# The first four modulation tiles as one-column fp32 matmuls, half rows, and moved modulation sums

## The chip, the cores and the metric

One Trainium2 chip, all 8 cores. Each core computes 128 of the 1024 output tokens from 640 tokens of input (512 of the past and its own 128), and no core waits for another. The metric is the device time in microseconds of the slowest core. The engines are PE (TensorE), DVE (VectorE), ACT (ScalarE), POOL (GpSimd) and SP (SyncE, which here only issues DMAs).

## The reference

One layer of a streaming encoder. What matters here is its beginning: nine vectors of modulation from `c`, and the first feed-forward block, which needs shift and scale of `mod0` before its first product.

```python
mod = (jax.nn.silu(c) @ w_ada[l] + b_ada[l]).reshape(B, N_SUB, 3, D_MODEL)
shift, scale, gate = mod[:, :, 0], mod[:, :, 1], mod[:, :, 2]
h = adaln_pre(x, g_norm[l, 0], shift[:, 0], scale[:, 0])      # rms_norm(x, g) * (1 + scale) + shift
x = x + FFN_RES * (1.0 + gate[:, 0])[:, None, :] * swiglu(h, w_ffn1_in[l], w_ffn1_out[l])
...                                                           # mixer with mod1, second feed-forward with mod2
x = rms_norm(x, g_final[l])
```

`D_MODEL` is 1024, the feed-forward width 2816. All data is float32.

## The kernel before

Every fp32 product with wide operands is made of three matmuls on operands that are split into a high and a low part: ACT casts the high part (`split_hi` for weights, line 676; `first_row` for activations, 712), DVE or POOL subtracts it to get the low part (`split_lo`, 1001; `first_low`, 1055), and `product` on PE (1467) multiplies high by high, high by low and low by high. Weights come as pieces of 512 KB into four `raw` slots (`load_chunk`, 503); a piece of the first block is two blocks of 128x512.

The modulation is 72 columns of 128 values. For each, a tile of `w_ada` (128x1024, 512 KB) is loaded (`load_ada`), and DVE multiplies it by a row of silu(c) that stands on all partitions and sums it (`ada_sum`, 1010). `ADA` gives the order: 16 tiles first, scale and shift of row 0, row 4, row 1, row 5 and so on (`K_ORDER`), then the rest. The first 16 have six slots, two in `ada_ring` and four in space that weights take later (slots 2 and 3 in the last weight slots of `w_hi` and `w_lo`, blocks 8 and 9); SP issues their loads. Later tiles have the two ring slots, ACT issues their loads (755), and the table `ADA_AT` says after which weight block DVE sums them.

The opening goes so. Five token tiles (128x1024) are squared by ACT, scaled by DVE and POOL and transposed by PE (1553), and DVE and ACT copy the two halves of the turned tile into `h_f` (`token_rows`, 1044 and 690). Then, row by row (a row is 128 features by 640 tokens): ACT applies scale and shift to the row and casts its two halves, DVE makes the low parts, and PE multiplies. A unit `first_units(i, j)` is row `K_ORDER[i]` times the weights of half tile j: two token halves of three matmuls each. There are 8 rows by 4 half tiles, 32 units; they make the gate and up halves of the hidden tiles G = 0 and 1. All engines run their instructions in the order of the program. Between the transposes and the units PE has `keep_warm`: four or five transposes of the identity into an unused bank behind a semaphore (1539), whose result nobody reads.

Then come hidden tiles G = 2 and 3, plain like the first two (96 matmuls each), the first down stage (8 tiles m, their sum added to x by DVE, 1193), and tiles from G = 4 on, which multiply seven combined operands instead of eight. Four of those, t1 to t4, are window sums of `h_f`, made by POOL (587) and DVE (1172) from the eighth row on, cast by ACT (816) and given low parts by DVE (1176) at the end of G = 2. PE may start G = 2 when the hidden product of G = 0 is made (`hid_done`): ACT's Silu (788), then DVE's product (1132). In the down stage it may go on to the third tile when the product of G = 3 is made.

Of the kernel before, what the change touches and what calls it, by code (L numbers as in the profile page):

```python
# [117 lines left out]
POOL_LOW = {MO + RING} | {down2_chunk(c) for c in range(NC2)}  # L118
RAW = 4
# [28 lines left out]
ADA_START = 2 * KD  # L148


ADA_AT = [UNIT[2] + 2, UNIT[2] + 3] + [UNIT[3] + i for i in (0, 1, 2)]
# [8 lines left out]
ADA_AT = dict(zip(ADA_AT, range(ADA_START, len(ADA))))  # L160
assert len(ADA_AT) == len(ADA) - ADA_START
# [11 lines left out]
def build(nc, xw, xt, w_ada, small, rows, weights, bias_rows, mask, out):  # L173
# [123 lines left out]
    with ctx:  # L297
# [8 lines left out]
        tok_in = [sem(f"tok_in{t}") for t in range(TT)]  # L306
        x_in = sem("x_in")
# [107 lines left out]

        def hi_of(n):

            return hi_done, n + 1

        def lo_of(n):  # L420

            d = sum(m in POOL_LOW for m in range(n + 1))
            return (lo_pool, d) if n in POOL_LOW else (lo_dve, n + 1 - d)

# [64 lines left out]
        def _(sp):  # L489
# [178 lines left out]
        def _(act):  # L668
# [31 lines left out]
            def first_row(i):  # L700
# [45 lines left out]
            split_hi(8)  # L746
            split_hi(9)

# [8 lines left out]
            def next_ada(n):  # L757

                if n in ADA_AT and ADA_AT[n] > ADA_START:
                    load_ada(ADA_AT[n] + 1)  # L760
# [8 lines left out]
            load_ada(ADA_START)  # L769
            load_ada(ADA_START + 1)  # L770
# [10 lines left out]
            for p in range(NP):  # L781
                for g in range(PARTS[p]):
                    G, b = PART0[p] + g, UNIT[PART0[p] + g]
                    if G < PLAIN:
# [3 lines left out]
                        nc.scalar.activation(halves(sil[G % 2][:]), both(up_pair(G)), ACT.Silu).then_inc(silu_done, 1)  # L788
                        for n in range(b, b + 4):
# [193 lines left out]
        def _(dve):  # L983
# [29 lines left out]

            def later_ada(n):

                if n in ADA_AT:
                    ada_sum(ADA_AT[n])

# [77 lines left out]
            ada_sum(0)  # L1096
            token_rows(4)
            ada_sum(1)
            split_lo(0)
            split_lo(1)  # L1100
            first_low(0)
            ada_sum(2)
            ada_sum(3)
            for i in range(1, KD):
                if i < 4:
                    split_lo(2 * i)
                    split_lo(2 * i + 1)
                if i < KD - 1:
                    ada_sum(2 * i + 2)
                first_low(i)  # L1110
                if i < KD - 1:
                    ada_sum(2 * i + 3)
            split_lo(8)
            split_lo(9)

            for p in range(NP):
                for g in range(PARTS[p]):
# [67 lines left out]
                if p == NP - 1:  # L1185
                    break
                for m in range(KD):
# [274 lines left out]
        def _(pe):  # L1462
# [38 lines left out]
            def plain_unit(n, j, k):  # L1501

                w = [part(t, n + k // KH, k % KH * P, P) for t in (w_hi, w_lo)]
                for e in range(2):
# [489 lines left out]
```

## Time and profile before

| | us |
|---|---|
| median of 3 runs (lowest 713.64) | 714.08 |
| the profiled execution | 713.7 |
| span of its slowest core (core 3), which the rows show | 711.9 |
| spans of the eight cores | 708.5 to 711.9 |
| PE busy in the span | 676.8 (95%) |
| DVE / ACT / POOL busy | 586.3 / 333.8 / 258.8 |

Times of rows are microseconds from the start of the span. A row of an engine in time gives the start, the duration, the engine, the line, the operation with what it writes and reads, and the count of like instructions that are merged; in brackets stands the time that the engine stood idle before, and what released it. Matmuls are pipelined, so durations overlap, and the distance of two starts tells the pace.

### The profile page before, as it was taken

What the parts mean: (1) busy time and instruction counts of PE and PEld (TensorE: products, weight loads), DVE (VectorE), ACT (ScalarE), POOL (GpSimd) and SP (SyncE); (2) the same over time, 40 slices, a digit from 0 to 9 for tenths busy, and PEclk for the clock granted to TensorE, in tenths of its full rate; (3) what the DMA queues carried; (4) which work ended last, traced back from release to release, by engine and by line L of the source; (5) the groups of instructions that cost most, each with busy time, mean ns of one, the idle gap of its engine ahead of it and who ended that gap; (6) DMA issues with size and microseconds to landing.
All of it is one profiled execution on the core that took longest, in us unless ns stands there. A gap on an engine that the chain in (4) does not pass through costs nothing.

```text
span 711.9 us, 10802 instructions; the slowest of 8 cores (708.5 to 711.9 us)
## 1 busy us (share of the span) xinstructions
PE 676.8 (95%) x4144; PEld 631.3 (89%) x4144; DVE 586.3 (82%) x771; ACT 333.8 (47%) x532; POOL 258.8 (36%) x165
## 2 busy tenths in 40 slices
PE   4699989999999999999999999999999988999995
PEld 3599989999999999999999999998888777787873
DVE  4987987999688988899868997678536798999986
ACT  5555422445213542245421444255525555988772
POOL 1006513562334515175233451341006643143342
PEclk9999999999999999999999999999999999999998
DMA  8999456236543454524544437239733549999990
GB/s 241 320 325 303 143 147 204 93 95 215 165 148 119 178 178 148 178 90 157 192 156 134 159 123 229 96 77 308 220 104 107 170 146 310 340 317 319 337 311 30
DMA packets 37923, 135.83 MB, mean 191 GB/s; under 512 B 4433, under 2 KB 4945, under 8 KB 37744
## 3 DMA queue, kind: packets, MB, share of 16 engines
q1 hardware_dynamic: 29520, 105.25, 46.1%
q10 hardware_dynamic: 8064, 29.36, 13.0%
q8 instruction: 33, 0.54, 0.3%
q0 software_dynamic: 288, 0.52, 0.2%
q14 instruction: 18, 0.15, 0.1%
HBM read 134.08 MB, written 0.52 MB: 189 GB/s over the span
## 4 chain that ended last, share of the span: by engine, by line
PE 74%; DVE 15%; issue 4%; DMA 3%; ACT 3%; POOL 1%; SPq 0%; ACTq 0%; POOLq 0%; DVEq 0%
PE pair L1467 70%; DVE w_lo L1001 6%; DMA raw<-weights 1%; DVE ada L1010 1%; DVE op_lo L1176 1%; DVE ada_ring L1010 1%; DMA x_tok<-xt 1%; PE pair L1782 1%; ACT w_hi L676 1%; PE pair L1750 1%; DVE op_lo L1055 1%; ACT h_f L708 1%; PE pair L1775 1%; DVE op_f L1172 1%; DMA ada_ring<-w_ada 1%
## 5 line engine op out<-in xcount | busy, mean ns | idle before, releaser
L1001 DVE TENSOR_TENSOR w_lo<-raw,w_hi 128x512 fp32r<-128x512 f32 (+1 forms) x200 | 231.2, 1174 | 46.9 <-ACT w_hi L676 46.3
L676 ACT CAST w_hi<-raw 128x512 fp32r<-128x512 f32 (+1 forms) x212 | 171.0, 819 | 148.1 <-PE pair L1467 114.6
L1467 PE MATMUL pair<-op_hi,w_hi 128*128 128x320 f32 x600 | 186.3, 310 | 4.9 <-DVE b_lo L1055 2.3
L1467 PE MATMUL pair<-op_hi,w_lo 128*128 128x320 f32 x600 | 185.6, 309 | 0.0
L1467 PE MATMUL pair<-op_lo,w_hi 128*128 128x320 f32 x600 | 185.6, 309 | 0.0
L1467 PEld LDWEIGHTS pair<-op_hi,w_hi 128*128 128x128 f32 x600 | 112.7, 188 | 6.4 <-DVE b_lo L1055 2.8
L1467 PE MATMUL pair<-hid_hi,w_hi 128*128 128x320 f32 (+2 forms) x352 | 109.9, 312 | 3.6 <-DVE sil L1132 2.5
L1467 PEld LDWEIGHTS pair<-op_lo,w_hi 128*128 128x128 f32 x600 | 112.8, 188 | 0.0
L1467 PEld LDWEIGHTS pair<-op_hi,w_lo 128*128 128x128 f32 x600 | 112.8, 188 | 0.0
L1467 PE MATMUL pair<-hid_hi,w_lo 128*128 128x320 f32 (+2 forms) x352 | 109.5, 311 | 0.0
L1467 PE MATMUL pair<-hid_lo,w_hi 128*128 128x320 f32 (+2 forms) x352 | 109.5, 311 | 0.0
L603 POOL TENSOR_TENSOR wsum<-raw 128x512 f32<-128x512 f32 x36 | 62.9, 1746 | 108.2 <-DVE w_lo L1001 90.7
L1010 DVE CUSTOM_DVE_ANT_0 ada_ring<-ada_ring,s_row,sm 128x1024 f32<-128x1024 f32 x62 | 86.8, 1399 | 8.6 <-DMA ada_ring<-w_ada 8.6
L676 ACT CAST w_hi<-wsum 128x512 fp32r<-128x512 f32 x72 | 44.6, 622 | 95.7 <-PE pair L1467 79.2
L1467 PE MATMUL pair<-w_hi,h_hi 128*128 128x512 f32 x216 | 85.9, 398 | 1.2 <-DVE w_lo L1001 0.7
L1467 PE MATMUL pair<-w_hi,h_lo 128*128 128x512 f32 x216 | 84.3, 390 | 0.0
L1467 PE MATMUL pair<-w_lo,h_hi 128*128 128x512 f32 x216 | 84.2, 390 | 0.0
L1001 DVE TENSOR_TENSOR w_lo<-wsum,w_hi 128x512 fp32r<-128x512 f32 x72 | 75.2, 1051 | 0.4 <-ACT w_hi L676 0.4
L1467 PEld LDWEIGHTS pair<-hid_hi,w_hi 128*128 128x128 f32 x352 | 66.8, 190 | 4.3 <-DVE sil L1132 2.8
L1467 PEld LDWEIGHTS pair<-hid_hi,w_lo 128*128 128x128 f32 x352 | 66.8, 190 | 0.0
L1467 PEld LDWEIGHTS pair<-hid_lo,w_hi 128*128 128x128 f32 x352 | 66.7, 190 | 0.0
L616 POOL TENSOR_TENSOR hid_lo<-sil,hid_hi 128x640 fp32r<-128x640 f32 x17 | 31.4, 1848 | 87.7 <-ACT hid_hi L779 87.7
(189 smaller groups left out, 912.1 us busy)
## 6 DMA issues: line engine op xcount, KB each, us to landing
raw<-weights SPq DMA_DIRECT2D x164, 512.0 KB, 7.6
ada_ring<-w_ada ACTq DMA_DIRECT2D x56, 512.0 KB, 4.8
ada<-w_ada SPq DMA_DIRECT2D x10, 512.0 KB, 11.0
ada_ring<-w_ada SPq DMA_DIRECT2D x6, 512.0 KB, 10.8
x_tok<-xt SPq DMA_DIRECT2D x5, 512.0 KB, 8.5
x<-xw SPq DMA_DIRECT2D x4, 640.0 KB, 13.0
bias<-bias_rows SPq DMA_DIRECT2D x8, 320.0 KB, 7.1
row<-rows SPq DMA_DIRECT2D x1, 1536.0 KB, 15.2
```

The lines of the kernel that those rows point to most:

```text
L603: nc.gpsimd.tensor_tensor(dst, x0, x1, f).then_inc(wsum_done, 1)
L616: nc.gpsimd.tensor_tensor(hid_lo[g][:], sil[G % 2][:], hid_hi[g][:].bitcast(F32), ALU.subtract).then_inc(hid_ready, 1)
L676: nc.scalar.copy(block_part(w_hi, n, 0, width(n)), source(n)).then_inc(hi_done, 1)
L708: nc.scalar.activation(row, row, ACT.Identity, bias=mcol(0, SHIFT, k), scale=mcol(0, SCALE, k))\
L1001: nc.vector.tensor_tensor(lo, source(n), hi.bitcast(F32), ALU.subtract).then_inc(lo_dve, 1)
L1010: nc.vector.tensor_tensor_reduce(out=w, in0=w, in1=s_row[:], scale=factor, scalar=sm[:, SM_BADA + f:SM_BADA + f + 1], op0=ALU.mult, op1=AL ...
L1055: nc.vector.tensor_tensor(lo, hf(K_ORDER[i], e), hi.bitcast(F32), ALU.subtract).then_inc(op_ready, 1)
L1172: nc.vector.tensor_tensor(dst, a, c, ALU.subtract).then_inc(t_dve, 1)
L1176: nc.vector.tensor_tensor(op(op_lo, name, 0, OPW), op(op_f, name, 0, OPW), op(op_hi, name, 0, OPW).bitcast(F32), ALU.subtract).then_inc(t_ ...
L1467: mm = nc.tensor.matmul(dst, a, b, start=first and i == 0, stop=read_between or (last and i == 2), skip_group_check=read_between)
L1750: return nc.tensor.matmul(pair[score_pair(h)][:, e * BANK:e * BANK + HALF], q_t[r, h // 2 * P:(h // 2 + 1) * P], k_sb[r, a:a + HALF], star ...
L1775: mm = nc.tensor.transpose(pair[P_PAIR][:, t * P:(t + 1) * P], s_buf[h % 2][:, t * P:(t + 1) * P], ident[:])
```

## The change

- **Columns.** The first four modulation tiles (scale and shift of rows 0 and 4) are no longer summed by DVE. The host lays these tiles out turned, PE multiplies each by the eight columns of silu(c) in eight fp32 matmuls with one moving column (`mod_column`), and DVE scales the 128x1 result out of PSUM (`ada_column`). Columns 0 and 1 stand ahead of the transposes of token tile 4, columns 2 and 3 behind the first unit. Of seven groups of fillers five go, and the other two get other conditions and counts: 33 identity transposes become 8.
- **Half rows.** Row 0 is modulated, cast and multiplied in two halves of 320 tokens; PE waits for the second half between them.
- **Order.** ACT and DVE get the casts, low parts and sums of the opening in another order, and PE takes units (0,2) and (1,2) ahead of row 1. On ACT, token 4 is squared and copied earlier.
- **Moved sums and loads.** Tiles 16 and 17 are summed at the end of DVE's opening instead of during G = 2, and SP loads them between weight pieces; piece 3 is loaded ahead of tiles 6 and 7, x two pieces later. Later sums move up by two places in the table, and one place in G = 3 less holds a sum. ACT's first load is tile 18, behind the sum of tile 16; its second stands behind the first Silu.
- **Low parts of t1 to t4.** Two stay at the end of G = 2 and two move to the first down stage, ahead of its first and behind its third residual.

```diff
+OPENING = (0, 1, 2, 3)
...
-ADA_AT = [UNIT[2] + 2, UNIT[2] + 3] + [UNIT[3] + i for i in (0, 1, 2)]
+ADA_EARLY = ADA_START + 2
+ADA_MM = 4
+ADA_AT = [UNIT[2] + 2, UNIT[2] + 3, UNIT[3]]
...
-ADA_AT = dict(zip(ADA_AT, range(ADA_START, len(ADA))))
+ADA_AT = dict(zip(ADA_AT, range(ADA_EARLY, len(ADA))))
...
@@ SP: order of loads @@
+            load_chunk(3)
             for t in range(ADA_SLOTS, ADA_START):
                 load_ada(t)
-                if t == ADA_SLOTS + 1:
-                    load_chunk(3)
             for c in range(4, FC + PIECES - MX):
-                if c == 6:
+                if c in (5, 6):
+                    t = ADA_START + c - 5
+                    sp.wait_ge(*ada_of(range(t % ADA_RING, ADA_START, ADA_SLOTS)[-1]))
+                    w, (loaded_sem, _) = ada_slot(t)
+                    sp.dma_start(w, w_ada[ADA[t]]).then_inc(loaded_sem, 16)
+                if c == 8:
                     sp.wait_ge(tok_mm, 2 * TT)
...
@@ ACT: first_row, order of the opening, loads of later tiles @@
                 if i == 0:
                     act.wait_ge(rows_dve, TT)
+                    act.wait_ge(*mod_of(0, SCALE, k))
+                    act.wait_ge(*mod_of(0, SHIFT, k))
+                    for e in range(2):
+                        nc.scalar.activation(hf(k, e), hf(k, e), ACT.Identity, bias=mcol(0, SHIFT, k),
+                                             scale=mcol(0, SCALE, k)).then_inc(half_row if e == 0 else hf_done, 1)
+                        act.wait_ge(half_row if e == 0 else hf_done, 1)
+                        nc.scalar.copy(h_operand(k, e)[0], hf(k, e)).then_inc(op_hi_done, 1)
+                    return
...
             token_rows(1)
+            token_square(4)
             token_rows(2)
-            token_square(4)
             token_rows(3)
+            token_rows(4)
             split_hi(0)
+            first_row(0)
             split_hi(1)
-            token_rows(4)
-            for i in range(KD):
-                if 1 <= i <= 3:
-                    split_hi(2 * i)
-                    split_hi(2 * i + 1)
+            first_row(1)
+            split_hi(2)
+            split_hi(3)
+            split_hi(4)
+            split_hi(5)
+            first_row(2)
+            split_hi(6)
+            split_hi(7)
+            for i in range(3, KD - 1):
                 first_row(i)
+            act.wait_ge(*ada_of(ADA_START - 2))
             split_hi(8)
             split_hi(9)
+            first_row(KD - 1)
...
-            load_ada(ADA_START)
-            load_ada(ADA_START + 1)
+            load_ada(ADA_EARLY)
...
                         nc.scalar.activation(halves(sil[G % 2][:]), both(up_pair(G)), ACT.Silu).then_inc(silu_done, 1)
+                        if G == 0:
+                            load_ada(ADA_EARLY + 1)
...
@@ DVE: columns, order of the opening, low parts of the window sums @@
+            def ada_column(t):
+                f = ADA[t]
+                (sub, part), k = divmod(f // KD, 3), f % KD
+                factor = sm[:, SM_GN + sub * KD + k:SM_GN + sub * KD + k + 1] if part == SCALE else 1.0
+                dve.wait_ge(mod_mm, t + 1)
+                nc.vector.tensor_scalar(mod[:, f:f + 1], bank[4 + t % 2][:, 0:1], factor,
+                                        sm[:, SM_BADA + f:SM_BADA + f + 1], ALU.mult, ALU.add).then_inc(ada_done, 1)
...
+            def low_t(i):
+                name = ("t2", "t3", "t1", "t4")[i]
+                dve.wait_ge(t_hi_done, i + 1)
+                nc.vector.tensor_tensor(op(op_lo, name, 0, OPW), op(op_f, name, 0, OPW), op(op_hi, name, 0, OPW).bitcast(F32),
+                                        ALU.subtract).then_inc(t_ready, 1)
...
-            ada_sum(0)
+            ada_column(0)
+            ada_column(1)
             token_rows(4)
-            ada_sum(1)
             split_lo(0)
+            first_low(0)
             split_lo(1)
-            first_low(0)
-            ada_sum(2)
-            ada_sum(3)
-            for i in range(1, KD):
-                if i < 4:
-                    split_lo(2 * i)
-                    split_lo(2 * i + 1)
-                if i < KD - 1:
-                    ada_sum(2 * i + 2)
+            ada_column(2)
+            ada_column(3)
+            first_low(1)
+            split_lo(2)
+            split_lo(3)
+            ada_sum(4)
+            ada_sum(5)
+            split_lo(4)
+            split_lo(5)
+            ada_sum(6)
+            first_low(2)
+            ada_sum(7)
+            split_lo(6)
+            split_lo(7)
+            for i in range(3, KD - 1):
+                ada_sum(2 * i + 2)
                 first_low(i)
-                if i < KD - 1:
-                    ada_sum(2 * i + 3)
+                ada_sum(2 * i + 3)
+            dve.wait_ge(*ada_of(ADA_START - 1))
             split_lo(8)
             split_lo(9)
+            first_low(KD - 1)
+            ada_sum(ADA_START)
+            ada_sum(ADA_START + 1)
...
                     if G == 2:
-                        for i, name in enumerate(("t2", "t3", "t1", "t4")):
-                            dve.wait_ge(t_hi_done, i + 1)
-                            nc.vector.tensor_tensor(op(op_lo, name, 0, OPW), op(op_f, name, 0, OPW),
-                                                    op(op_hi, name, 0, OPW).bitcast(F32), ALU.subtract).then_inc(t_ready, 1)
+                        low_t(0)
+                        low_t(1)
...
+                if p == 0:
+                    low_t(2)
                 for m in range(KD):
...
+                    if p == 0 and m == 2:
+                        low_t(3)
...
@@ PE: columns in place of fillers, order of the opening @@
+                    if opening and e:
+                        pe.wait_ge(op_ready, 2)
...
+            def mod_column(t):
+                w, ready = ada_slot(t)
+                pe.wait_ge(*ready)
+                if t >= 2:
+                    pe.wait_ge(*ada_of(t - 2))
+                for k in range(KD):
+                    mm = nc.tensor.matmul(bank[4 + t % 2][:, 0:1], w[:, k * P:(k + 1) * P], sm[:, SM_C + k:SM_C + k + 1],
+                                          start=k == 0, stop=k == KD - 1)
+                mm.then_inc(mod_mm, 1)
...
                     pe.wait_ge(rows_dve, 3)
                     pe.wait_ge(rows_act, 3)
-                    keep_warm(tok_sq_done, TT, 5)
+                    mod_column(0)
+                    mod_column(1)
...
-            keep_warm(rows_dve, TT, 4)
-            keep_warm(*ada_of(1), 5)
-            keep_warm(hf_done, 1, 4)
+            keep_warm(half_row, 1, 4)
...
-            for i, j in ((0, 0), (1, 0), (0, 1), (1, 1), (2, 0), (2, 1), (0, 2), (1, 2), (2, 2), (3, 0), (3, 1), (3, 2),
-                         (0, 3), (1, 3), (2, 3), (3, 3)):
+            for i, j in ((0, 0), (1, 0), (0, 1), (1, 1), (0, 2), (1, 2), (2, 0), (2, 1), (2, 2), (0, 3), (1, 3), (2, 3),
+                         (3, 0), (3, 1), (3, 2), (3, 3)):
                 first_units(i, j)
-                if i + j == 0:
-                    keep_warm(*ada_of(2), 5)
-                    keep_warm(*ada_of(3), 5)
-                    keep_warm(hf_done, 2, 5)
+                if (i, j) == (0, 0):
+                    mod_column(2)
+                    mod_column(3)
+                    keep_warm(hf_done, 2, 4)
...
@@ host: layout of the first four tiles @@
+    w_ada = g["w_ada"][0].T.reshape(9 * KD, P, D).copy()
+    for f in ADA[:ADA_MM]:
+        w_ada[f] = w_ada[f].reshape(P, KD, P).transpose(2, 1, 0).reshape(P, D)
```

## Rows read from the trace of the kernel before

**Rows 1.** Chain that ended last, shares of the span by engine
```profile
PE 74%; DVE 15%; issue 4%; DMA 3%; ACT 3%; POOL 1%; SPq 0%; ACTq 0%; POOLq 0%; DVEq 0%
```

**Rows 2.** PE in time: start, duration, engine, line, operation, count [idle before <-releaser]
```profile
16.72 0.77 PE L1539 MATMUL pair<-ident 128*128 128x128 f32 x5
...
18.20 1.09 PE L1553 MATMUL pair<-ident,x_tok 128*128 128x128 f32 x8 [0.71 <-DVE x_tok L1039]
...
23.72 0.60 PE L1467 MATMUL pair<-op_hi,w_hi 128*128 128x320 f32 x1 [0.76 <-DVE b_lo L1055]
...
29.46 0.42 PE L1467 MATMUL pair<-op_hi,w_hi 128*128 128x320 f32 x1 [1.35 <-DVE op_lo L1055]
...
33.95 0.41 PE L1467 MATMUL pair<-op_hi,w_hi 128*128 128x320 f32 x1 [1.57 <-DVE b_lo L1055]
...
58.88 0.41 PE L1467 MATMUL pair<-op_hi,w_hi 128*128 128x320 f32 x1
```

**Rows 3.** PE in time, after the fourth plain tile
```profile
95.12 0.41 PE L1467 MATMUL pair<-hid_hi,w_hi 128*128 128x320 f32 x1 [2.54 <-DVE sil L1132]
```

**Rows 4.** PE in time: first transposes, then the statistics products
```profile
3.44 1.94 PE L1532 MATMUL pair<-ident,sm 128*128 128x128 f32 x8 [3.44 <-ACT sm L728]
...
464.06 0.83 PE L1490 MATMUL pair<-ones,acc 128*128 128x1 f32 x6
464.75 0.81 PE L1494 MATMUL pair<-ones,sq 128*128 128x1 f32 x6
```

**Rows 5.** DVE in time, opening to first down stage
```profile
21.13 1.29 DVE L1001 TENSOR_TENSOR w_lo<-raw,w_hi 128x512 fp32r<-128x512 f32 x2
...
22.77 0.49 DVE L1055 TENSOR_TENSOR op_lo<-h_f,op_hi 128x320 fp32r<-128x320 f32 x1 [0.35 <-ACT op_hi L712]
...
23.58 1.34 DVE L1010 CUSTOM_DVE_ANT_0 ada<-ada,s_row,sm 128x1024 f32<-128x1024 f32 x1
...
24.85 1.28 DVE L1010 CUSTOM_DVE_ANT_0 ada<-ada,s_row,sm 128x1024 f32<-128x1024 f32 x1
...
52.35 1.88 DVE L1055 TENSOR_TENSOR op_lo<-h_f,op_hi 128x320 fp32r<-128x320 f32 x2 [1.85 <-ACT op_hi L712]
...
79.89 9.72 DVE L1176 TENSOR_TENSOR op_lo<-op_f,op_hi 128x1280 fp32r<-128x1280 f32 x4 [0.58 <-ACT op_hi L816]
...
107.74 2.31 DVE L1010 CUSTOM_DVE_ANT_0 ada_ring<-ada_ring,s_row,sm 128x1024 f32<-128x1024 f32 x1
...
124.20 1.28 DVE L1010 CUSTOM_DVE_ANT_0 ada_ring<-ada_ring,s_row,sm 128x1024 f32<-128x1024 f32 x1 [4.24 <-DMA ada_ring<-w_ada]
```

**Rows 6.** ACT and its DMA issues (ACTq) in time, opening
```profile
19.41 1.15 ACT L676 CAST w_hi<-raw 128x512 fp32r<-128x512 f32 x2 [2.17 <-DMA raw<-weights]
...
21.32 0.92 ACT L708 ACTIVATE h_f<-h_f,mod 128x640 f32<-128x640 f32 x1 [0.29 <-DVE mod L1010]
...
27.18 0.82 ACT L712 CAST op_hi<-h_f 128x320 fp32r<-128x320 f32 x2
...
51.87 4.46 ACTq L755 DMA_DIRECT2D ada_ring<-w_ada  x1
...
56.38 0.77 ACTq L755 DMA_DIRECT2D ada_ring<-w_ada  x1
...
57.19 0.71 ACT L788 ACTIVATE sil<-pair 128x640 f32<-128x640 f32 x1 [3.46 <-PE pair L1467]
```

**Rows 7.** Stretches: length, busy by engine, granted clock, DMA share, GB/s
```profile
25.00:30.00 5.00, 3.65 (x21) 3.37 (x20) 5.00 (x9) 2.88 (x5) 0.00 (x0) 0.78 1.02 321
...
95.00:100.00 5.00, 4.79 (x20) 4.54 (x21) 3.29 (x6) 1.04 (x2) 0.00 (x0) 0.66 1.03 250
```

**Rows 8.** POOL in time, the first window sum
```profile
51.91 0.89 POOL L587 TENSOR_TENSOR op_f<-h_f 128x320 f32<-128x320 f32 x1 [34.55 <-ACT h_f L708]
```

**Rows 9.** DMA queues from 51 to 57: packets, MB, share of 16 engines
```profile
q1 hardware_dynamic: 398, 1.78, 94.8%
q14 instruction: 1, 0.01, 0.7%
```

More of the change, by code:

```diff
@@ L159 @@
 LATE_ADA = {UNIT[G] + 1 for G in range(PLAIN, KF)}
-ADA_AT = dict(zip(ADA_AT, range(ADA_START, len(ADA))))
-assert len(ADA_AT) == len(ADA) - ADA_START
+ADA_AT = dict(zip(ADA_AT, range(ADA_EARLY, len(ADA))))
+assert len(ADA_AT) == len(ADA) - ADA_EARLY
 ADA_RING, ADA_SLOTS = 2, 6
@@ L306, in build @@
         tok_in = [sem(f"tok_in{t}") for t in range(TT)]
+        half_row, mod_mm = sem("half_row"), sem("mod_mm")
         x_in = sem("x_in")
@@ L414, in last_piece, with turn_of @@
             return max(b, UNIT[G] + 6) if G >= PLAIN and b < UNIT[G] + 7 else b
+        def turn_of(n):
+            return OPENING[n] if n < len(OPENING) else n
         def hi_of(n):
-            return hi_done, n + 1
+            return hi_done, turn_of(n) + 1
         def lo_of(n):
             d = sum(m in POOL_LOW for m in range(n + 1))
-            return (lo_pool, d) if n in POOL_LOW else (lo_dve, n + 1 - d)
+            return (lo_pool, d) if n in POOL_LOW else (lo_dve, turn_of(n) + 1 - d)
         def ada_of(t):
@@ L757, in next_ada @@
             def next_ada(n):
-                if n in ADA_AT and ADA_AT[n] > ADA_START:
+                if n in ADA_AT and ADA_AT[n] > ADA_EARLY:
                     load_ada(ADA_AT[n] + 1)
@@ L1499, in half_bank, with plain_unit @@
                 return pair[j][:, e * BANK:e * BANK + HALF]
-            def plain_unit(n, j, k):
+            def plain_unit(n, j, k, opening=False):
                 w = [part(t, n + k // KH, k % KH * P, P) for t in (w_hi, w_lo)]
                 for e in range(2):
+                    if opening and e:
+                        pe.wait_ge(op_ready, 2)
                     hi, lo = h_operand(k, e)
@@ L1538, in keep_warm @@
                 for k in range(count):
-                    nc.tensor.transpose(pair[2][:, k * P:(k + 1) * P], ident[:], ident[:])
+                    nc.tensor.transpose(pair[1][:, k * P:(k + 1) * P], ident[:], ident[:])
+            def mod_column(t):
[7 more added lines that the diff above has]
+                mm.then_inc(mod_mm, 1)
             for t in range(TT):
@@ L1556, in _ @@
                         mm.then_inc(tok_mm, 1)
-            keep_warm(rows_dve, TT, 4)
-            keep_warm(*ada_of(1), 5)
-            keep_warm(hf_done, 1, 4)
+            keep_warm(half_row, 1, 4)
             def first_units(i, j):
-                pe.wait_ge(op_ready, 2 * i + 2)
+                pe.wait_ge(op_ready, 2 * i + (1 if i + j == 0 else 2))
                 if i < 2:
                     pe.wait_ge(*lo_of(2 * j + i))
-                mm = plain_unit(2 * j, j, K_ORDER[i])
+                mm = plain_unit(2 * j, j, K_ORDER[i], i + j == 0)
                 if i == KD - 1:
                     mm.then_inc(chunk_done, 2)
-            for i, j in ((0, 0), (1, 0), (0, 1), (1, 1), (2, 0), (2, 1), (0, 2), (1, 2), (2, 2), (3, 0), (3, 1), (3, 2),
-                         (0, 3), (1, 3), (2, 3), (3, 3)):
+            for i, j in ((0, 0), (1, 0), (0, 1), (1, 1), (0, 2), (1, 2), (2, 0), (2, 1), (2, 2), (0, 3), (1, 3), (2, 3),
+                         (3, 0), (3, 1), (3, 2), (3, 3)):
                 first_units(i, j)
-                if i + j == 0:
-                    keep_warm(*ada_of(2), 5)
-                    keep_warm(*ada_of(3), 5)
-                    keep_warm(hf_done, 2, 5)
+                if (i, j) == (0, 0):
+                    mod_column(2)
+                    mod_column(3)
+                    keep_warm(hf_done, 2, 4)
             for i in range(4, KD):
@@ L1963 @@
     bias_ext = np.pad(g["rel_bias"][0][:, :2 * MAX_REL], ((0, 0), (T + P - 1 - 2 * MAX_REL, 0)), mode="edge")
+    w_ada = g["w_ada"][0].T.reshape(9 * KD, P, D).copy()
+    for f in ADA[:ADA_MM]:
+        w_ada[f] = w_ada[f].reshape(P, KD, P).transpose(2, 1, 0).reshape(P, D)
     shared = {
-        "w_ada": g["w_ada"][0].T.reshape(9 * KD, P, D),
+        "w_ada": w_ada,
         "rows": np.concatenate([g["w_conv"][0].reshape(-1), g["b_conv"][0], g["g_attn_out"][0], g["g_conv_out"][0],
```

## The prediction, made blind

> **What bounds the kernel now.** I read the chain that ended last first: 74% of it is PE and 15% DVE [rows 1], so the time falls only where PE's matmuls start earlier or stop waiting. The busy time in short stretches and PE's own sequence then show where PE stands still near the edits. In the opening PE finishes the transposes of token tile 4 at about 19.3, starts the first unit (six matmuls) at 23.72, the second only at 29.46, waits once more, and from 33.95 runs without a hole [rows 2]. Between 33.95 and 58.88 it does 28 of the 32 opening units, 168 matmuls in 24.9 us, which is 0.148 each and 0.89 per unit. What it waits for before that are the modulation sums, 1.25 us each on DVE, which is busy all the time from 23.58 on [rows 5]. Meanwhile the DMA engines are full (share 1.02 at 321 GB/s in 25 to 30) [rows 7]. The second place is the end of the fourth plain tile: PE's matmul at 95.12 comes after 2.54 us of standing still and is released by DVE's hidden product [rows 3], with four DVE subtractions of 128x1280 ahead of it, 9.72 us together [rows 5]; the granted clock is 0.66 in the stretch after the hole [rows 7].
>
> All times below are positions in the span of the profiled core, and "after" is the same core with the change.
>
> **Price of a column.** The nearest rows are the statistics products, fp32 with 128x1 moving: three products give six records, and the six of one place start at 464.06, those of the next at 464.75, 0.115 each [rows 4]. A modulation column is eight such products, 16 records, so 1.8 us. From below: one record per product, 0.9 us. From above: the first transposes, eight in 1.94 us [rows 4], 0.24 per record, 3.9 us. I take 1.8, from the row with the same operation. For true FP32 the Trainium skill (FP8 and Floating Point Precision, section TensorE Precision Notes) counts four passes through the array. These rows show two records per product, and by four of this length a column would be 3.6 us. On DVE each of the four columns replaces a sum of 1.25 us by an operation on 128x1.
>
> **First unit.** Columns 0 and 1 stand where five fillers start at 16.72 and have the same releaser, token rows 2 copied out; they run to 20.3. Token tile 4 is behind them in PE's queue, so its transposes come at 20.3 to 21.4 instead of 18.20 to 19.29: 2.1 us later [rows 2]. Behind that: ACT's copy of the turned rows, priced as a 128x512 cast (1.15 for two), to 22.0; the cast of weight block 0, now behind that copy, to 22.5; half a row of modulation at half of 0.92, its cast at half of 0.82, DVE's low part 0.49, with about 0.05 at each hand-over: 24.0 against 23.72 [rows 2, 5, 6]. So half rows give back what the columns cost. The second half has one activation and one cast more and its three matmuls end at 25.3.
>
> **Second unit.** Only then do columns 2 and 3 run: 25.3 to 28.9. DVE's two small operations to 29.3, row 1 on ACT (0.92, two casts 0.82) and DVE's low part of the second half (0.49): PE starts (1,0) at 31.7 against 29.46. In this time DVE idles, since its next sums are ordered behind the low part of row 1; before, it did sums and low parts here without a hole [rows 5]. That idle time, about 5 us, eats the four sums that were saved.
>
> **Rest of the opening.** On ACT the casts of blocks 2 and 3 are now behind row 1: 32.2. DVE then has, in order: low parts of blocks 2, 3 to 32.8; sums 4, 5 to 35.3; low parts of 4, 5 (0.6 each) to 36.5; sum 6 to 37.75; low part of row 2 (0.8) to 38.55. PE has six units done at 37.8 and starts (2,0) at 38.6, where before it was at 33.95 with four done: 26 units of 0.89 are left, 38.6 + 23.1 = 61.7. DVE's side: from 38.55 nine sums (11.3), four low parts of blocks (2.4), four of rows (3.2) and about 1 us of waits for ACT's casts: 56.4. Row 7's low part meets POOL's window sums as before, 1.88 for the pair against 0.49 for one [rows 5, 8]: 58.3, plus four units, 61.8. Both limits agree; the opening ends at 61.8 against 58.8.
>
> **The loads.** SP now sends weight piece 3 ahead of tiles 6 and 7, tiles 16 and 17 between pieces 4, 5 and 6, and x two pieces later. I cost these at nothing: a tile is 512 KB, 1.6 us at 321 GB/s, so tile 17, issued once sum 13 frees its slot at about 51, lands near 56, ahead of its use at 60; x is wanted only when the first down tiles are finished, after 95 [rows 3]. If that cover were gone, each late tile would cost its 1.6 us.
>
> **First hidden product: a new wait.** ACT's first DMA issue of the run takes 4.46 us before, 51.87 to 56.33, the next one 0.77; ACT's first Silu follows at 57.19 and PE's next tile 1.69 later at 58.88 with hardly a hole, since PE was still at its opening units [rows 2, 6]. In that stretch the data queue holds the engines at 94.8% and one packet of instructions is fetched [rows 9], which fits an issue held up by code that waits behind data. After the change the same first issue (tile 18) stands on ACT ahead of that Silu and waits for sum 16. Sum 16 comes behind row 7's low part, at 58.3, beside POOL's sums: 2.31, as a sum beside POOL took [rows 5, 8] (1.25 without, the lower bound): 60.6. Issue to 65.1, Silu and hidden product 1.7: PE goes on at 66.7, 4.9 us after it ran dry, against 58.88 before: 7.8 later.
>
> **Fourth tile.** Two of the four 128x1280 subtractions (2.43 each) and one sum (1.25) leave DVE's path to the hidden product: 6.1 us earlier against its stage, where PE waited 2.54 [rows 3, 5]. The hole goes away: -2.5. The two subtractions move to the first down stage, where DVE waits 4.24 us for a tile at 120 [rows 5]; without that cover 2.4 to 4.9 would fall on the residuals, of which PE needs the first only three tiles later. The half-clock stretch behind that hole goes too, but the hole at 62 is longer than that one, so I expect the clock to fall there instead and set the two off.
>
> **Sum.** +7.8 - 2.5 = +5.3 on a span of 711.9, with 1.8 around it (713.7 for the profiled execution): 719.0. The median of the three runs, 714.08, is 0.4 above the profiled execution, which is less than what the steps leave open, so I keep 719. I forecast a small loss, inside 2%.
>
> **Rivals.**
> *The first issue is short.* If ACT's issue takes 0.77 as the second one did, ACT is free at 61.4 and sum 17 (2.3) is late next, to 62.9, then the product: PE goes on at 63.8. 4.9 - 2.5 = +2.4: 716. For it: only the first issue of the run is long. Against it: it is still the first, and the queue is as full.
> *Cheap columns, ending faster.* At 0.9 us per column four columns cost 3.6 less on the path: the opening ends at 58.2, sum 16 at 57.0 and PE goes on at 63.1, which is 4.2 - 2.5 = +1.7: 715.5. This becomes a gain from the point where PE goes on before 61.4. With a short issue as well, sum 17 ends at 59.3 and PE goes on at 60.2: 1.3 - 2.5 = -1.2, and about 1.7 more if no stretch at half clock follows, 711. For it: nothing here shows what bounds the pace of such short products. Against it: those statistics rows are back to back and give 0.115.
> *Slow columns through the clock.* With some twenty fillers fewer between 19 and 29 the granted clock, 0.78 in 25 to 30 already [rows 7], may be at its lower level through columns 2 and 3: up to 2.1 more for each if the record doubles, +4.2: 723.
> *Four record pairs per product.* 3.6 per column, the first two ahead of the first unit, the others ahead of the second: +7.2 on the forecast, 726, slower by 1.7%, and beyond 2% from about 4.2 us per column on. The page on precision, above, counts so; the statistics rows show half of it.
>
> **How the numbers follow.** Forecast 0.48 (own range 716 to 721.5); short issue 0.17; cheap columns 0.14; clock 0.10; four pairs 0.06; anything else 0.05. The range from 711 to 723.5 leaves out about 0.1 on the slow side and under 0.1 on the fast one. Faster by over 2% (below 699.8) needs a gain that none of the cases has: 0.01; slower by over 2% (above 728.4) 0.03; within 2%, about what a measurement of this kernel can tell from no change, 0.96.
>
> **What would show it.** Right: 16 records of 0.11 per column; token 4's transposes near 20.3; first unit near 24, second near 31.7; DVE idle between 25.4 and 30.8; an ACT issue of over 4 us just ahead of the first Silu; a PE hole of some 5 us near 62 and none near 92. Wrong: (1,0) ahead of 29.5, or the plain tiles continuing without a hole; both together mean that the kernel gained.

## The result, and the profile after

The changed kernel takes 727.71 us (median, 725.85 to 729.82) where the kernel before takes 713.46 beside it on the same chip: a ratio of 1.0204, interval 1.0184 to 1.0223. That is +14.3 us where +5.3 was forecast, above the upper end of the range (723.5).

| | before | after |
|---|---|---|
| profiled execution, us | 713.7 | 728.9 |
| spans of the eight cores, us | 708.5 to 711.9 | 716.3 to 727.1 |
| mean granted clock of the cores | 0.990 to 0.995 | 0.970 to 0.981 |
| PE busy, us (slowest core) | 676.8 | 694.0 |

The rows after are of core 6, the slowest. The shares by engine of the chain that ended last, against [rows 1]:

```profile
PE 83%; DVE 9%; issue 3%; ACT 2%; DMA 1%; POOL 1%; SPq 0%; POOLq 0%; ACTq 0%
```

PE's share rises and DVE's falls, and PE is busy 17 us longer although 25 identity transposes left it: it works more slowly. PE in time, against [rows 2, 3] (start, duration, engine, line, operation, count, idle before and releaser):

```profile
16.25 5.61 PE L1608 MATMUL pair<-sm,ada_ring 128*128 128x1 f32 x32
21.72 1.95 PE L1625 MATMUL pair<-ident,x_tok 128*128 128x128 f32 x8
...
26.43 0.63 PE L1525 MATMUL pair<-op_hi,w_hi 128*128 128x320 f32 x1
...
28.44 6.82 PE L1608 MATMUL pair<-sm,ada 128*128 128x1 f32 x32
36.58 1.12 PE L1599 MATMUL pair<-ident 128*128 128x128 f32 x4 [1.33 <-ACT h_f L728]
38.00 0.63 PE L1525 MATMUL pair<-op_hi,w_hi 128*128 128x320 f32 x1 [0.30 <-DVE op_lo L1100]
...
69.52 0.41 PE L1525 MATMUL pair<-op_hi,w_hi 128*128 128x320 f32 x1 [0.60 <-DVE sil L1188]
...
107.18 0.64 PE L1525 MATMUL pair<-hid_hi,w_hi 128*128 128x320 f32 x1 [3.96 <-DVE sil L1188]
...
144.07 0.60 PE L1525 MATMUL pair<-op_hi,w_hi 128*128 128x320 f32 x1 [2.17 <-issue]
```

Columns 0 and 1 take 5.4 us, columns 2 and 3 6.8. Token 4's transposes take 1.95 where [rows 2] have 1.09. The first unit starts at 26.43, the second at 38.00 (before 29.46). PE goes on after the first hidden product with 0.60 of idling. Ahead of the third down tile it idles 3.96 us (before 2.54 [rows 3]), and a hole of 2.17 stands in the first combined tile, G = 4. What PE's columns run at is in the stretches (busy by PE, PEld, DVE, ACT, POOL, then granted clock, DMA share, GB/s), against [rows 7]:

```profile
20.00:25.00 5.00, 3.67 (x17) 3.27 (x17) 1.07 (x3) 1.30 (x3) 0.00 (x0) 0.50 0.99 314
25.00:30.00 5.00, 4.59 (x18) 4.01 (x19) 2.21 (x4) 2.35 (x5) 0.00 (x0) 0.50 0.96 345
30.00:35.00 5.00, 5.00 (x25) 5.00 (x25) 0.28 (x1) 0.00 (x0) 0.00 (x0) 0.50 0.51 175
35.00:40.00 5.00, 3.37 (x13) 2.89 (x13) 3.17 (x6) 3.82 (x7) 0.00 (x0) 0.50 0.41 132
...
105.00:110.00 5.00, 2.82 (x10) 2.82 (x11) 5.00 (x6) 0.72 (x1) 0.84 (x1) 0.65 0.33 105
```

The granted clock is at the lower level, 1.2 GHz, from 17.8 on, in the middle of columns 0 and 1, to 41.7. It is there even from 30 to 35, where PE is busy all the time with columns. Before, 25 to 30 had 0.78 [rows 7]. Two more things stand in these lines: DVE and ACT do almost nothing from 30 to 35, and the DMA engines, which were full before, are half empty. DVE in time, against [rows 5]:

```profile
31.88 0.28 DVE L1049 TENSOR_SCALAR mod<-pair,sm 128x1 f32<-128x1 f32 x1 [3.74 <-PE pair L1608]
35.30 0.22 DVE L1049 TENSOR_SCALAR mod<-pair,sm 128x1 f32<-128x1 f32 x1 [3.14 <-PE pair L1608]
37.05 0.89 DVE L1100 TENSOR_TENSOR op_lo<-h_f,op_hi 128x320 fp32r<-128x320 f32 x2 [1.54 <-ACT op_hi L732]
...
83.67 1.29 DVE L1030 TENSOR_TENSOR w_lo<-raw,w_hi 128x512 fp32r<-128x512 f32 x2 [6.23 <-ACT w_hi L688]
...
96.08 4.71 DVE L1061 TENSOR_TENSOR op_lo<-op_f,op_hi 128x1280 fp32r<-128x1280 f32 x2 [0.58 <-ACT op_hi L845]
...
108.98 1.48 DVE L1061 TENSOR_TENSOR op_lo<-op_f,op_hi 128x1280 fp32r<-128x1280 f32 x1
...
124.28 1.48 DVE L1061 TENSOR_TENSOR op_lo<-op_f,op_hi 128x1280 fp32r<-128x1280 f32 x1
```

ACT and its DMA issues, against [rows 6], with SP's DMA issues in a fence of their own:

```profile
66.94 0.38 ACTq L783 DMA_DIRECT2D ada_ring<-w_ada  x1
67.37 0.71 ACT L815 ACTIVATE sil<-pair 128x640 f32<-128x640 f32 x1 [3.91 <-PE pair L1525]
...
83.02 1.14 ACT L688 CAST w_hi<-raw 128x512 fp32r<-128x512 f32 x2 [9.39 <-DMA raw<-weights]
```

```profile
32.19 9.86 SPq L517 DMA_DIRECT2D ada<-w_ada  x4
44.20 2.34 SPq L517 DMA_DIRECT2D ada_ring<-w_ada  x2
...
59.52 2.86 SPq L539 DMA_DIRECT2D x<-xw  x4
62.94 22.38 SPq L511 DMA_DIRECT2D raw<-weights  x5
```

SP issues in the order of the program. The load that stands next for a slot of column 2 waits for that column to be read, until 32.19, and everything behind it waits along: x goes out at 59.5, the next weight pieces only from 62.9. ACT waits 9.39 us for the first of these, which lands at 83.00 behind the last part of x (80.67), and the low parts of DVE wait behind ACT. That chain, not the subtractions alone, now ends ahead of the third down tile.

All experiments below ran on two other chips, where most cores have a granted clock of 0.81 in the last 100 us. The kernel before takes 722.9 us on the one (two low parts moved, no columns, fillers among columns, the first run with x later) and 722.3 on the other (all the rest), so the runs are compared as ratios to the kernel before on the same chip. The ratios leave out executions in which one die had a lower clock than the other and the time was longer. This table has the medians over the eight cores, read from each trace, in us: start of the first and second unit, PE going on after the first hidden product, third down tile, longest idling of PE around that tile, longest idling around the first combined tiles (120 to 150), and time at half clock from 14 to 70.

| kernel | ratio | unit 1 | unit 2 | going on | 3rd down tile | hole there | hole at G = 4 | half clock |
|---|---|---|---|---|---|---|---|---|
| before (first chip) | 1 | 23.5 | 29.2 | 59.5 | 94.8 | 2.1 | 0.1 | 3.4 |
| after (first chip) | 1.0204 | 25.6 | 37.1 | 68.7 | 104.8 | 2.6 | 1.7 | 20.5 |
| after, again | 1.0174 | 25.3 | 36.8 | 68.4 | 103.5 | 1.7 | 1.3 | 20.5 |
| no columns | 1.0051 | 22.5 | 29.2 | 60.7 | 96.0 | 1.7 | 2.3 | 3.4 |
| no columns, x later | 1.0021 | 22.5 | 29.2 | 60.7 | 94.3 | 0 | 2.2 | 3.4 |
| after, x later | 1.0140 | 25.8 | 37.4 | 68.9 | 102.4 | 0 | 2.9 | 20.5 |
| columns alone | 1.0090 | 24.8 | 33.2 | 62.9 | 98.1 | 1.7 | 0.4 | 13.7 |
| idle columns | 1.0066 | 25.3 | 31.3 | 61.0 | 95.6 | 0.9 | 0.1 | 10.2 |
| after, fillers kept | 1.0141 | 25.0 | 34.4 | 65.8 | 100.9 | 1.7 | 2.5 | 10.2 |
| fillers among columns | about 1.020 | 25.8 | 38.1 | 69.6 | 105.7 | 2.0 | 2.6 | 20.5 |
| two low parts moved | 1.0003 | 23.2 | 29.0 | 58.8 | 92.3 | 0 | 2.1 | 0 |
| both ahead of 1st residual | 0.9974 | 23.2 | 28.9 | 58.8 | 92.3 | 0 | 0.5 | 1.7 |
| the same and half rows | 0.9987 | 22.8 | 29.6 | 58.9 | 92.4 | 0 | 1.4 | 0 |

### The profile page after: what moved, and what is told of

The parts are those of the page before. It is cut to its first block, busy times and chain, and to the rows that moved or that the text cites. A ratio compares the mean times of both kernels' runs of the same rounds, so it can differ in the third digit from the quotient of the medians.

```text
span 727.1 us, 10881 instructions; the slowest of 8 cores (716.3 to 727.1 us)
## 1 busy us (share of the span) xinstructions
PE 694.0 (95%) x4183; PEld 649.3 (89%) x4183; DVE 580.7 (80%) x767; ACT 333.3 (46%) x533; POOL 258.8 (36%) x165
## 4 chain that ended last, share of the span: by engine, by line
PE 83%; DVE 9%; issue 3%; ACT 2%; DMA 1%; POOL 1%; SPq 0%; POOLq 0%; ACTq 0%
PE pair L1525 77%; DVE w_lo L1030 3%; PE pair L1608 2%; DMA x_tok<-xt 1%; DVE ada_ring L1039 1%; PE pair L1852 1%; DVE ada L1039 1%; DVE op_lo L1100 1%; PE pair L1820 1%; DVE op_lo L1061 1%; ACT h_f L728 1%; ACT w_hi L688 1%; PE pair L1930 1%; PE pair L1845 1%; POOL w_lo L584 0%
## 5 line engine op out<-in xcount | busy, mean ns | idle before, releaser
L615 POOL TENSOR_TENSOR wsum<-raw 128x512 f32<-128x512 f32 x36 | 62.1, 1725 | 100.9 <-DVE w_lo L1030 85.0
L1030 DVE TENSOR_TENSOR w_lo<-wsum,w_hi 128x512 fp32r<-128x512 f32 x72 | 71.2, 995 | 0.9 <-ACT w_hi L688 0.9
## 6 DMA issues: line engine op xcount, KB each, us to landing
row<-rows SPq DMA_DIRECT2D x1, 1536.0 KB, 14.3
```

The costliest lines, as they stand in the source:

```text
L615: nc.gpsimd.tensor_tensor(dst, x0, x1, f).then_inc(wsum_done, 1)
L1030: nc.vector.tensor_tensor(lo, source(n), hi.bitcast(F32), ALU.subtract).then_inc(lo_dve, 1)
```

## The experiments

### The moved low parts alone

The theory after the result: the columns lower PE's clock and hold up the opening, and loads and order cost the rest. The first pair takes the parts of the change that have nothing to do with the columns. The kernel before with two of the four low parts moved as in the change:

```diff
                     if G == 2:
-                        for i, name in enumerate(("t2", "t3", "t1", "t4")): ...
+                        low_t(0)
+                        low_t(1)
...
+                if p == 0:
+                    low_t(2)
                 for m in range(KD):
...
+                    if p == 0 and m == 2:
+                        low_t(3)
```

> The kernel before with one part of the change alone: two of the four 128x1280 subtractions moved from the end of G = 2 to the first down stage. If DVE's lateness makes the hole of 2.5 us ahead of the third down tile, the hole and the stretch at half clock behind it go: 709 to 711.5 against 713.5. Rival: the hidden product of G = 3 waits for something else (a weight piece, ACT), then the hole stays and the time is 713.5 within 1.

Measured: 1.0003, interval 0.9993 to 1.0013. The hole ahead of the third down tile is gone, so that step of the prediction holds by itself; the gain in time that was expected of it isn't there. On all eight cores a new hole of 0.9 to 3.8 us stands at G = 4 (core 3, PE in time):

```profile
127.67 0.39 PE L1476 MATMUL pair<-op_hi,w_hi 128*128 128x320 f32 x1 [3.01 <-issue]
```

PE goes on 0.1 us behind DVE's product of 127.09, and DVE comes to G = 4 late. In DVE's time on the same core the subtraction behind the third residual takes 2.58 us beside POOL, and the wait for a tile that was named as its cover is still 4.11 us long (4.24 in [rows 5]):

```profile
105.70 2.58 DVE L1023 TENSOR_TENSOR op_lo<-op_f,op_hi 128x1280 fp32r<-128x1280 f32 x1
...
112.19 1.28 DVE L1010 CUSTOM_DVE_ANT_0 ada_ring<-ada_ring,s_row,sm 128x1024 f32<-128x1024 f32 x1
...
121.89 1.28 DVE L1010 CUSTOM_DVE_ANT_0 ada_ring<-ada_ring,s_row,sm 128x1024 f32<-128x1024 f32 x1 [4.11 <-DMA ada_ring<-w_ada]
...
127.09 0.48 DVE L1132 TENSOR_TENSOR ub<-pair,u 128x320 f32<-128x320 f32 x1
```

```profile
113.51 0.33 ACTq L755 DMA_DIRECT2D ada_ring<-w_ada  x1
```

ACT issues that tile's load at 113.51, right behind the sum that ends at 113.47 and frees the slot, and it lands at 121.87, 8.4 us later; before, the same load went out at 115.60 and landed at 124.18, 8.6 later. So a subtraction ahead of that sum moves the load, and the wait moves along instead of absorbing it.

Then both ahead of the first residual, where DVE waits for PE anyhow (`low_t(2)` and `low_t(3)` ahead of the loop over m):

> The kernel before with two of the four 128x1280 subtractions moved behind the hidden product of the fourth tile, both ahead of the first residual (in the change the second of them stands behind the third residual, where DVE's residuals set the pace). If that second one is what gives the gain of 3.8 us at the third down tile back by the tile after the down stage: 0.995 to 0.998 of before. Rival: the gain is lost elsewhere, 0.999 to 1.001 as with the one move alone.

Measured: 0.9974, interval 0.9962 to 0.9986, as expected: 1.9 us faster than before, and more than that faster than the change. Of the 2.5 us by which the third down tile comes earlier (92.3 for 94.8; the 3.8 of the expectation is too much) most is kept. The pair costs 2.88 us on core 3, 1.44 each, and the hole at G = 4 falls from 2.1 to 0.5:

```profile
95.44 2.88 DVE L1023 TENSOR_TENSOR op_lo<-op_f,op_hi 128x1280 fp32r<-128x1280 f32 x2
```

### Without the columns

The changed kernel with DVE's sums and the old fillers in place of the four columns; order, half rows, loads and moved low parts stay:

```diff
-            ada_column(0)
-            ada_column(1)
+            ada_sum(0)
             token_rows(4)
+            ada_sum(1)
...
-                    mod_column(0)
-                    mod_column(1)
+                    keep_warm(tok_sq_done, TT, 5)
```

> The change without its columns: DVE sums tiles 0 to 3 again and PE has the fillers of before at their places; half rows, the new order on DVE, ACT, SP and PE and the moved sums stay. Theory 1 (the columns and the clock that falls under them cost the time): the granted clock in 20 to 40 is about that of before, the second unit starts near 30, and the time is 709 to 714. Theory 2 (the new order of loads, casts and sums costs it): 720 or more.

Measured: 1.0051, interval 1.0036 to 1.0066. The second unit is at 29.2 again and the half clock at 3.4 us, as the first theory had them, but the time lies between the two theories (up to 1.001, and from 1.009 on). The columns, with the fillers that they replaced, carry 1.0174 / 1.0051 = 1.012, about 8.8 of the loss of 12.6 us, and order, loads and low parts the other 0.5%. The two kernels with x later, below, give 1.012 as well, both on one chip. The hole ahead of the third down tile is still there (core 3):

```profile
96.59 0.41 PE L1525 MATMUL pair<-hid_hi,w_hi 128*128 128x320 f32 x1 [1.69 <-DVE sil L1188]
```

The changed kernel as it is, once more:

> The changed kernel itself once more, to stand beside the others of this call on the same chip. 1.018 to 1.022 of before; second unit near 37, a hole of 2 to 5 us ahead of the third down tile.

Measured: 1.0174, interval 1.0140 to 1.0208, a little under the expectation; the second unit is at 36.8, the hole 1.7 us at the median.

### The loads of x

The changed kernel with x four weight pieces later:

```diff
-                if c == 8:
+                if c == 12:
```

> The change with the four loads of x issued four weight pieces later still (behind piece 11). Theory 3 (the hole ahead of the third down tile, 4.0 us and a longer stretch at half clock, comes from weight piece 8, which lands at 83 behind x and holds ACT for 9.4 us and DVE behind it): piece 8 lands near 71, the hole goes, 720 to 724 against 727.7. Rival: DVE is late for its own work, the hole stays, 727 within 1.

Measured: 1.0183, interval 1.0113 to 1.0252. The hole ahead of the third down tile is 0 on every core, so the late pieces behind x made it. But the time, with a wide interval, doesn't show the gain that was expected. So once more, beside the same edit on the kernel without columns:

> The changed kernel without columns (DVE's sums and the old fillers, 1.0051), and x loaded four weight pieces later. Theory (what remained there is the hole ahead of the third down tile, from weight pieces that land behind x): hole of 1.8 gone, ratio 1.0015 to 1.004. Rival (the new order of casts, sums and low parts costs it): ratio 1.0045 to 1.007 whether the hole goes or not.

> The changed kernel with x loaded four weight pieces later, once more, beside the same without columns. Theory (the hole ahead of the third down tile goes, but the opening's loss of about 8 us stays): ratio 1.010 to 1.0145, against 1.0174 of the changed kernel itself on this chip. Rival (what the hole gives is lost again by the first tiles of G = 4, as with one moved subtraction alone): ratio 1.0155 to 1.019.

Measured: without columns 1.0021 (1.0011 to 1.0032) against 1.0051 (1.0036 to 1.0066, on the other chip) with x early: 0.3%, 2.2 us, that the place of x cost. The hole is gone and the third tile 1.7 us earlier (94.3 for 96.0); at G = 4 a hole of 2.2 us stays, about what it was with x early (2.3). With the columns 1.0140 (1.0101 to 1.0178): the hole is gone again, but the interval reaches that of the change itself, so what it gives in time there isn't settled. What remains without columns and with x late, 0.2%, is by elimination order, half rows and the low part behind the third residual.

### The columns by themselves

Is it the short matmuls that lower the clock, or the fillers that are missing? Three kernels. The change with one identity transpose behind every second product of a column:

```diff
                 for k in range(KD):
                     mm = nc.tensor.matmul(bank[4 + t % 2][:, 0:1], ...)
+                    if k % 2:
+                        nc.tensor.transpose(pair[1][:, k * P:(k + 1) * P], ident[:], ident[:])
```

> The change with one transpose of the identity behind every second product of a column, 16 in all. Theory 1: the granted clock stays at 1.00 through the columns, a column takes 16 x 0.115 + 4 x 0.14 = 2.4 us instead of 2.7 to 3.4, the second unit starts about 4 us earlier, and the time is 722 to 725 against 727.7. Rival: the columns are slow by themselves, the transposes only add about 0.6 to 0.9 each column, and the time is 729 to 732.

Measured: 738.0 and 736.8 us against a median of 722.7, about 1.020, without an interval: missed, as 725 against the 713.5 of the first chip would be 1.016. On core 1 the clock falls within the first columns, transposes or not: four records take 0.50 us at 20.71, then 0.85.

```profile
20.71 0.50 PE L1608 MATMUL pair<-sm,ada_ring 128*128 128x1 f32 x4
21.08 0.31 PE L1613 MATMUL pair<-ident 128*128 128x128 f32 x1
21.22 0.59 PE L1608 MATMUL pair<-sm,ada_ring 128*128 128x1 f32 x4
21.68 0.45 PE L1613 MATMUL pair<-ident 128*128 128x128 f32 x1
21.92 0.85 PE L1608 MATMUL pair<-sm,ada_ring 128*128 128x1 f32 x4
```

The change with all old groups of fillers kept around the columns:

> The change with the fillers of before put back around the columns, at the old conditions. Theory 1a (the granted clock falls because the columns take the place of the matmuls, whatever fillers stand near them): half clock from about 20 to 41 as in the change, second unit at 37 to 39, 1.018 to 1.025 of before. Theory 1b (it falls because the fillers are gone): the clock is held as before, columns 1.8 us each, second unit at 31 to 33, 1.008 to 1.013.

Measured: 1.0141, interval 1.0110 to 1.0172, between the two theories, and not clearly apart from the change in time. Half clock falls from 20.5 to 10.2 us and the second unit comes at 34.4 instead of 36.8. So the columns bring the clock down even with the fillers around them, and without the fillers it stays down longer. And the kernel before with four columns that nobody reads (products of constants), in place of 15 fillers, DVE's sums kept:

```diff
-                    keep_warm(tok_sq_done, TT, 5)
+                    pe.wait_ge(tok_sq_done, TT)
+                    idle_column(0)
+                    idle_column(1)
```

> The kernel before with four idle columns (eight fp32 matmuls of the identity with one moving column each, results unused) on PE: two in place of the five fillers ahead of token tile 4, two in place of two groups of five fillers behind the first unit. DVE still makes all sums, so nothing waits for the columns but PE itself; the output is the reference's. Theory 1a: granted clock at half for most of 20 to 35, each column 2.3 to 3.4 us, the first unit 4 to 6 us later, the second 3 to 5 later, 1.004 to 1.008 of before. Rival (price without the clock): columns 1.8 us each, first unit 2.5 to 3 later, second unit at most 1 later, 1.000 to 1.002.

Measured: 1.0066, interval 1.0042 to 1.0089, within the range of the first theory, though its details are not all met: at the median the two units are 1.8 and 2.0 us late. The cores fall into two groups. On five the clock comes back to 1.00 between the pairs (half clock 6.8 to 10.2 us in all, second unit at 30.2 to 31.3); on cores 1, 5 and 7 it stays down from the first pair to past 40 (20.5 to 23.9, second unit at 35.4 to 38.0). On core 3 a pair takes 3.6 us at full clock, and the transposes right behind it are at half clock (1.93 for eight, against 1.09 in [rows 2]):

```profile
15.82 3.73 PE L1544 MATMUL pair<-ones,ident 128*128 128x1 f32 x32
19.41 1.93 PE L1560 MATMUL pair<-ident,x_tok 128*128 128x128 f32 x8
```

At last the real columns alone, in the order of the kernel before, whole rows, old loads, and the fillers that were not replaced kept:

> The kernel before with the four columns alone: ahead of the transposes of token tile 4 and behind the first unit, in place of 15 fillers, and DVE's four first sums replaced by the operations on 128x1; its order, whole rows, loads and remaining fillers as before. Theory (the columns lower PE's granted clock and delay token tile 4, which costs more than the four sums of 1.25 us save): half clock for 12 to 20 us of the first 60, second unit at 31 to 34 against 29.2, ratio 1.003 to 1.009. Rival (the columns are a gain and order and loads are the loss): second unit at 26 to 28.5, ratio 0.994 to 0.999.

Measured: 1.0090, interval 1.0062 to 1.0117, as the theory had it. The second unit comes at 33.2, so the four sums that DVE is spared are worth less than what PE pays. On core 3 both pairs run at full clock, at 1.8 a column as forecast, and still the second unit is some 4 us late: the clock falls right behind each pair, and columns 2 and 3 stand between the first unit and row 1:

```profile
16.45 3.78 PE L1559 MATMUL pair<-sm,ada_ring 128*128 128x1 f32 x32
20.10 1.95 PE L1576 MATMUL pair<-ident,x_tok 128*128 128x128 f32 x8
...
25.94 3.63 PE L1559 MATMUL pair<-sm,ada 128*128 128x1 f32 x32
30.89 1.33 PE L1550 MATMUL pair<-ident 128*128 128x128 f32 x5 [1.32 <-ACT h_f L710]
33.15 0.63 PE L1478 MATMUL pair<-op_hi,w_hi 128*128 128x320 f32 x1 [0.93 <-DVE op_lo L1066]
```

### Half rows alone

The kernel with both low parts ahead of the first residual (0.9974), and the half rows as well:

> The kernel with both moved subtractions ahead of the first residual (0.9974), and the half rows of row 0 as well, nothing else. Theory (the first unit starts 0.4 to 0.9 us earlier, but the second waits for the sums as before): second unit within 0.5 us of 29.0, ratio 0.996 to 0.9985. Rival (the earlier unit is kept to the end): 0.7 us or more below, ratio 0.9935 to 0.9965.

Measured: 0.9987, interval 0.9976 to 0.9998: no gain, and a little outside the expectation. The first unit is 0.3 us earlier, the second 0.7 later (29.6 against 28.9). The fastest version of all these stays the one with the two low parts ahead of the first residual, 0.9974.

## Why the prediction was wrong

The sign was right, and in the main the place: on core 6, PE goes on 10.6 us late behind the opening, of 15.2 at the end. The size was not, 14.3 instead of 5.3 us. In the profiled executions, core 6 after against the forecast:

- **Price of a column: the step that failed.** The step said 1.8 us from the statistics rows, the same in all four. That is the price at full clock (460 to 465 has a granted clock of 1.00): 3.6 us a pair on core 3 of the idle columns and of the columns alone. In the change the clock fell within the first pair or right behind it. The first pair took 5.4 us on core 6 and 3.6 to 4.2 on the others, the second 6.8 on all eight, 0.21 per record instead of 0.115. The upper bound of 3.9 held it, but the step chose by likeness of operation and did not ask at what clock those rows had run. The Trainium skill (TensorE: Matmul & The Clock Gate, section LDWEIGHTS) prices a weight load at its columns divided by 1.2, in ns; an estimate by that page is 107 ns for 128 columns. The record of 0.115 is near it, and the one of 0.213 at half clock is nearly twice that.
- **The clock rival.** It named the mechanism and the missing fillers but let the slow clock begin after the first unit and cost 4.2 us, with a chance of 0.10. In fact the columns themselves bring it down, so it covers columns 0 and 1 as well, token 4's transposes, the first unit and the fillers. The second unit adds up so: columns 0 and 1 end at 21.7 instead of 20.3 (1.4), the transposes are 0.9 longer, 0.1 at the hand-overs; the first unit's matmuls 0.7 longer; columns 2 and 3 3.2 longer; that is the 6.3 us between 31.7 forecast and 38.0. This is a sum of durations; no run held the clock up under all columns, so the share of the clock in the time isn't measured by itself.
- **What hangs on the columns: right.** Token 4's transposes behind the columns, DVE and ACT idle while PE does columns 2 and 3 (3.74 and 3.14 us on DVE, 8.19 on ACT), and row 1 only behind them: all as written, and larger. From the second unit to the end of the opening 30.1 us were forecast and 30.9 came.
- **First DMA issue: wrong, in the other direction.** 4.46 us were carried over from [rows 6] and gave a hole of 4.9. The first issue took 0.38 and the hole 0.60. So PE goes on at 69.52 where 66.7 was forecast: 7.1 lost in the opening, 4.3 won here, and this second miss hid part of the first by luck. The rival of the short issue, at 0.17, had this step. The step read [rows 9] rightly but did not ask what ACT does ahead of the issue: it now stands behind a wait for sum 16, and the packet of instructions has moved at 62.8 to 63.5, while the issue starts only at 66.94.
- **The loads: wrong.** They were costed at nothing because "x is wanted only when the first down tiles are finished". When x is wanted is not the question: weight pieces stand behind x in SP's queue, and SP's queue stands behind slots that columns 2 and 3 free late. ACT waits to 83.02 for a piece, and the hole ahead of the third down tile, which was to go away (-2.5), grew to 3.96 instead. With x behind the pieces it is 0 on every core. In time the place of x is worth 0.3% without columns.
- **The moved low parts: half right.** They do empty the hole by themselves, but the cover named, DVE's wait of 4.24 us for a tile, does not absorb the one behind the third residual, since the load it waits for is issued behind the sum that the subtraction delays: the hole comes back at G = 4 (2.1 us at the median). With both ahead of the first residual the gain stays.
- **The clock behind the holes.** The half-clock stretch was set off against one at 62 that never came. Core 6 has one of 6.8 us behind the hole at 107 and one of 3.4 behind that at 144; with those holes they make most of the last 3 us, from 12.1 late at the third down tile to 15.2 at the end. Core 2, with 2.2 us of hole at the third tile and no half clock behind it, ends at 716.3.
- **Four pairs.** This rival's 726 comes nearest to the time, but its mechanism is not there: a column has 16 records, two for each product, as in [rows 4].

Against the sum, at the end of the span (727.1 for 717.2): +7.1 in the opening, -4.3 at the first issue, +4.0 at the third down tile, +3.1 behind it, 9.9 together.

## What to carry to other kernels

A row gives the price of an operation at the clock that PE had there; where the change replaces what PE did, ask first at which clock the new operation will run and what it leaves for the instructions behind it. Work moved from a busy DVE to PE gained nothing here, where every engine then waited for PE: the four sums of 1.25 us were hidden behind nothing, and neither were the columns that replaced them. A load that is early enough for its own user may still be too early for what stands behind it in an in-order queue.

## What was not expected of the hardware

- One-column fp32 matmuls did not hold the granted clock. It fell to 1.2 GHz within the first pair or at most 0.7 us behind it on all eight cores of the change, of the idle columns and of the columns alone; with fillers around the columns it did so on six cores (up to 0.9 us behind), and with a transpose behind every second product on seven; on the others it fell at 25.3 to 29.4. In the change it stayed there while PE had no hole (30 to 35: PE busy 5.00 of 5.00, clock 0.50), and was back at 41.7, behind 3.7 us of dense matmuls.
- ACT's first DMA issue takes 4.46 us in one kernel and 0.38 in another, both the first on that queue, with the DMA engines as full (94.8% [rows 9], and 0.99 from 65 to 70). What differs on all eight cores is when the one packet of instructions moves. Before, it moves while the issue is under way (core 3: 54.84 to 55.50), and the issue ends 0.8 to 1.2 us behind it. In the change ACT waits for sum 16 ahead of the issue, and the packet has moved 3.4 us or more before it starts. The columns have no part in it: with them alone the issue takes 4.1 to 5.8 us, in the change without them 0.39. In the run with half rows and the old order the packet moves from 0.9 us ahead of the issue's start to 0.9 behind it, and the issue takes 0.8 to 2.5.
- The granted clock of 0.81 over the last 100 us was on the chips of the experiments and not on the first, with the same kernel. The Trainium skill (TensorE: Matmul & The Clock Gate, section Seeing it yourself) tells of a limiter at 13/16 that comes on once three cores of a die run dense matmuls. The level agrees with the 0.81 of these rows, but the first chip shows 1.00 through the same matmuls.
